# Preparing weights in two steps of the chunk loop instead of three, and summing the late gate rows earlier

**Profiler page.** How to read it: one execution, slowest core, us unless ns; L and a number is a source line. 1 busy time by engine, 2 the same in 40 slices (tenths; PEclk the granted TensorE clock), 3 DMA queues, 4 the chain that set the end, 5 groups by cost and what they waited for, 6 DMA issues and landing times. The chain is left out here.

```text
span 2782.3 us, 44947 instructions
## 1 busy us (share of the span) xinstructions
PE 2507.2 (90%) x17415; PEld 1544.9 (56%) x17415; DVE 1673.6 (60%) x3330; ACT 837.9 (30%) x1273; POOL 399.9 (14%) x385
## 2 busy tenths in 40 slices
PE   2699999969998999599959999999999968999998
PEld 0355545557776777445536666666666643444444
DVE  6446455536888786558857777777777755223222
ACT  2324333314434444134432223222222223111110
POOL 0123222300000000012232211222212200000000
PEclk6799999979999999699979999999999989999999
DMA  8334434271232410244312221222221226323321
GB/s 253 104 114 152 147 122 132 73 245 55 84 144 83 147 60 14 89 157 136 106 36 72 77 72 59 65 71 76 76 70 50 77 92 231 102 77 88 91 75 44
DMA packets 194611, 279.60 MB, mean 100 GB/s; under 512 B 16296, under 2 KB 131544, under 8 KB 192332
## 3 DMA queue, kind: packets, MB, share of 16 engines
q1 hardware_dynamic: 194517, 278.34, 31.5%
HBM read 203.02 MB, written 75.29 MB: 100 GB/s over the span
## 5 line engine op out<-in xcount | busy, mean ns | idle before, releaser
L326 PE MATMUL d_po<-d_w,d_a_parts 128*128 128x512 f16 x704 | 268.1, 381 | 27.6 <-DVE d_w L2851 27.0
L327 PE MATMUL d_po<-d_w,d_a_parts 128*128 128x512 f16 x704 | 267.9, 381 | 0.0
L328 PE MATMUL d_po<-d_w,d_a_parts 128*128 128x512 f16 x704 | 267.8, 380 | 0.0
L2375 PE MATMUL py<-h_parts,wide_weights 128*128 128x384 f16 (+1 forms) x792 | 246.4, 311 | 17.9 <-DVE u_p L2511 17.9
L2376 PE MATMUL py<-h_parts,wide_weights 128*128 128x384 f16 (+1 forms) x792 | 246.0, 311 | 0.0
L2377 PE MATMUL py<-h_parts,wide_weights 128*128 128x384 f16 (+1 forms) x792 | 246.0, 311 | 0.0
L326 PE MATMUL prj<-w_heads,h_parts_t 128*128 128x512 f16 x512 | 196.7, 384 | 10.8 <-DVE h_parts_t L943 5.4
L327 PE MATMUL prj<-w_heads,h_parts_t 128*128 128x512 f16 x512 | 196.2, 383 | 0.0
L328 PE MATMUL prj<-w_heads,h_parts_t 128*128 128x512 f16 x512 | 195.9, 383 | 0.0
L2838 DVE SCALAR_TENSOR_TENSOR d_out<-d_po,d_scale,g_p 128x1024 f32<-128x1024 f32 x16 | 20.5, 1283 | 287.4 <-PE d_po L328 287.4
L326 PE MATMUL m_prj<-m_h,w_heads 128*128 128x128 f16 (+1 forms) x1088 | 178.9, 217 | 12.7 <-DMA m_h<-h_parts 11.4
(11 more groups left out here) (455 smaller groups left out, 5652.1 us busy)
## 6 DMA issues: line engine op xcount, KB each, us to landing
C_new<-in_w_up_dram SPq DMA_DIRECT2D x11, 2048.0 KB, 7.7
u_raw<-in_w_up_dram SPq DMA_DIRECT2D x44, 512.0 KB, 5.8
d_a<-act_cols SPq DMA_DIRECT2D x15, 1408.0 KB, 7.4
act_cols<-u_a SPq DMA_DIRECT2D x44, 384.0 KB, 2.4
win_raw<-in_w_in_dram SPq DMA_DIRECT2D x8, 2048.0 KB, 14.9
win_raw<-in_w_ada_dram SPq DMA_DIRECT2D x8, 2048.0 KB
u_wd<-in_w_down_dram SPq DMA_DIRECT2D x22, 512.0 KB, 4.0
d_raw<-in_w_down_dram SPq DMA_DIRECT2D x11, 1024.0 KB, 7.1
```

Source lines behind the costliest of these rows:

```text
L326: nc.tensor.matmul(out, left[0], right[0], start=(k == 0), stop=False)
L327: nc.tensor.matmul(out, left[0], right[1], start=False, stop=False)
L328: return nc.tensor.matmul(out, left[1], right[0], start=False, stop=last)
L2375: nc.tensor.matmul(out, left[0], right[0], start=(start and k == 0), stop=False, skip_group_check=True)
```

**Old kernel.**

- median of 3 runs: 2782.95 us (2782.03 to 2784.18)
- profiled execution, its own time: 2784.18 us
- span of the profile: 2782.3 us
- busy share PE, DVE, ACT, POOL: 90%, 60%, 30%, 14%
- mean granted TensorE clock: 0.948
- retention stage, about: 100 to 605 us
- mLSTM stage, about: 605 to 1165 us

**Task.**

```python
mod = silu(c) @ w_ada + b_ada            # six pieces: sh1, sc1, g1, sh2, sc2, g2
h = rms_norm(x, norm1_w) * (1 + sc1) + sh1
rq, rk, rv, rg, mq, mk, mv, mo, mi, mf = split(h @ w_in)
# retention, chunk after chunk, 4 heads
s = einsum('bhtd,bhsd->bhts', qc, kc) * inner
o = einsum('bhts,bhse->bhte', s, vc) + einsum('bhtd,bhde->bhte', qc * qdec, S)
S = cdec * S + einsum('bhsd,bhse->bhde', kc * kdec, vc)
y_r = head_norm(o) * silu(rg)
# mLSTM, chunk after chunk, 4 heads: gates, running maximum, state C, normaliser n
x = x + g1 * (concat([y_r, y_m]) @ w_out)
```

**Modification.** In the retention stage a block of weights now takes two steps: the first finds the maximum, waits for it over partitions and sets the scale (find_scale); the second cuts. The loop over blocks covers steps 2 to 9, steps 10 to 13 are plain. The eight late pieces go with steps 2 to 9, one in each, and their sum on VectorE stands before the state update of the step instead of at its end. GpSimd's reduction stands at the end of the first step instead of behind sin_part in the second. In the mLSTM stage the blocks use the same find_scale, and both cuts move one step ahead, while GpSimd's program stays.

```diff
--- before.py
+++ after.py
@@ -295,12 +295,10 @@
         sp.wait_ge(self.lo_cut, b + 1)
         sp.dma_start(self.parts[b], self.cut[:]).then_inc(self.parts_free, 16)
 
-    def find_max(self, dve, b):
+    def find_scale(self, dve, b):
+        steps = Steps(dve, self.steps, 6 * b)
         dve.wait_ge(self.landed, 16 * b + 16)
         self.nc.vector.tensor_reduce(self.red[:, 0:1], self.raw[:], AX.XY, ALU.max, apply_absolute_value=True).then_inc(self.maxed, 1)
-
-    def set_scale(self, dve, b):
-        steps = Steps(dve, self.steps, 6 * b)
         dve.wait_ge(self.all_maxed, b + 1)
         power_of_two(self.nc, steps, self.red[:, 1:2], self.red[:, 2:3], self.red[:, 3:4], self.bits[:])
         self.nc.vector.tensor_copy(self.inv[:, bass.ds(b, 1)], self.red[:, 3:4]).then_inc(self.scaled, 1)
@@ -662,26 +660,25 @@
             step(3)
             save_late(1, 1)
             load_late(2, 0)
-            step(4)
             prep.store_parts(sp, 0)
             prep.load_raw(sp, 1)
             with sp.Fori(1, LATE // 2 - 1) as b:
-                step(3 * b + 2)
+                step(2 * b + 2)
                 save_late(2 * b, 0)
                 load_late(2 * b + 1, 1)
-                step(3 * b + 3)
+                step(2 * b + 3)
                 save_late(2 * b + 1, 1)
                 load_late(2 * b + 2, 0)
-                step(3 * b + 4)
                 prep.store_parts(sp, b)
                 prep.load_raw(sp, b + 1)
-            step(NCH - 5)
+            step(LATE)
             save_late(LATE - 2, 0)
             load_late(LATE - 1, 1)
-            step(NCH - 4)
+            step(LATE + 1)
             save_late(LATE - 1, 1)
-            step(NCH - 3)
             prep.store_parts(sp, 3)
+            with sp.Fori(LATE + 2, NCH - 2) as c:
+                step(c)
             load_rope(NCH - 1, P, (NCH - 1) * P)
             save_h(NCH - 1, P)
             norm.load_x(sp, io["x_sample"].rearrange("b s n -> (b s) n"), NCH, NS)
@@ -798,13 +795,10 @@
             pe.wait_ge(s["sc_here"], 1)
             step(1, P, P, P)
             step(2, P, P, P, 0)
-            step(3, P, P, P, 1, 1)
-            step(4, P, P, P, None, 2)
-            with pe.Fori(1, LATE // 2) as b:
-                step(3 * b + 2, P, P, P, 2 * b, 2 * b)
-                step(3 * b + 3, P, P, P, 2 * b + 1, 2 * b + 1)
-                step(3 * b + 4, P, P, P, None, 2 * b + 2)
-            step(NCH - 2, P, P, P, None, LATE)
+            with pe.Fori(1, LATE) as p:
+                step(p + 2, P, P, P, p, p)
+            with pe.Fori(LATE + 2, NCH - 1) as c:
+                step(c, P, P, P, None, LATE)
             step(NCH - 1, P, P, NS)
             last_step(NCH, P)
 
@@ -919,10 +913,14 @@
 
             norm.square(act, 2, P)
             step(1, P, P, P, P, qs_p)
-            with act.Fori(0, 4) as b:
-                step(3 * b + 2, P, P, P, P, qs_p)
-                step(3 * b + 3, P, P, P, P, qs_p)
-                step(3 * b + 4, P, P, P, P, qs_p, lambda: prep.cut_hi(act, b))
+            step(2, P, P, P, P, qs_p)
+            step(3, P, P, P, P, qs_p, lambda: prep.cut_hi(act, 0))
+            with act.Fori(1, 4) as b:
+                step(2 * b + 2, P, P, P, P, qs_p)
+                step(2 * b + 3, P, P, P, P, qs_p, lambda: prep.cut_hi(act, b))
+            step(10, P, P, P, P, qs_p)
+            with act.Fori(11, NCH - 2) as c:
+                step(c, P, P, P, P, qs_p)
             step(NCH - 2, P, P, P, NS, qs_p)
             step(NCH - 1, P, P, NS, 0, qs_p)
             decode_qk(NCH)
@@ -1025,13 +1023,13 @@
                 probs(c - 1, Ta, mask)
                 if Tn:
                     h_lo(c + 1, Tn)
+                if late:
+                    late_sum(*late, steps)
                 state(c - 1)
                 norm_y(c - 1, Ta, steps)
                 gate(c, T)
                 if Tnn:
                     norm.norm(dve, c + 2, Tnn)
-                if late:
-                    late_sum(*late, steps)
                 if between:
                     between()
 
@@ -1039,10 +1037,13 @@
             per, more = 1 + 3, 3
             step(1, P, P, P, P, Steps(dve, s["steps"], base.n), mask_p)
             with dve.Fori(0, 4) as b:
-                steps = Steps(dve, s["steps"], base.n + per + b * (3 * per + 2 * more))
-                step(3 * b + 2, P, P, P, P, steps, mask_p, lambda: prep.find_max(dve, b), (2 * b, 0))
-                step(3 * b + 3, P, P, P, P, steps, mask_p, lambda: prep.set_scale(dve, b), (2 * b + 1, 1))
-                step(3 * b + 4, P, P, P, P, steps, mask_p, lambda: prep.cut_lo(dve, b))
+                steps = Steps(dve, s["steps"], base.n + per + 2 * b * (per + more))
+                step(2 * b + 2, P, P, P, P, steps, mask_p, lambda: prep.find_scale(dve, b), (2 * b, 0))
+                step(2 * b + 3, P, P, P, P, steps, mask_p, lambda: prep.cut_lo(dve, b), (2 * b + 1, 1))
+            with dve.Fori(10, NCH - 2) as c:
+                steps = Steps(dve, s["steps"], base.n + (c - 1) * per + LATE * more)
+                step(c, P, P, P, P, steps, mask_p)
+                assert steps.n == per
             steps = Steps(dve, s["steps"], base.n + (NCH - 3) * per + LATE * more)
             step(NCH - 2, P, P, P, NS, steps, mask_p)
             step(NCH - 1, P, P, NS, 0, steps, mask_p)
@@ -1104,20 +1105,21 @@
 
             def step(c, T, Ta, Tnn, dec, between=None):
                 sin_part(c, T)
-                if between:
-                    between()
                 head_rstd(c - 1, Ta)
                 decay_k(c, T, dec)
                 gate_weight(c, T)
                 if Tnn:
                     norm.rms(pool, c + 2, Tnn)
+                if between:
+                    between()
 
             norm.rms(pool, 2, P)
             step(1, P, P, P, dec_p)
             with pool.Fori(0, 4) as b:
-                step(3 * b + 2, P, P, P, dec_p)
-                step(3 * b + 3, P, P, P, dec_p, lambda: prep.reduce(pool, b))
-                step(3 * b + 4, P, P, P, dec_p)
+                step(2 * b + 2, P, P, P, dec_p, lambda: prep.reduce(pool, b))
+                step(2 * b + 3, P, P, P, dec_p)
+            with pool.Fori(10, NCH - 2) as c:
+                step(c, P, P, P, dec_p)
             step(NCH - 2, P, P, NS, dec_p)
             step(NCH - 1, P, P, 0, dec_p)
             step(NCH, NS, P, 0, dec_s)
@@ -1538,8 +1540,8 @@
             step(1, P, P)
             with act.Fori(0, 2) as b:
                 step(4 * b + 2, P, P)
-                step(4 * b + 3, P, P)
-                step(4 * b + 4, P, P, lambda: prep.cut_hi(act, b))
+                step(4 * b + 3, P, P, lambda: prep.cut_hi(act, b))
+                step(4 * b + 4, P, P)
                 step(4 * b + 5, P, P)
             with act.Fori(10, NCH) as c:
                 step(c, P, P)
@@ -1724,11 +1726,11 @@
             step(1, P, P, Steps(dve, s["steps"], base.n))
             with dve.Fori(0, 2) as b:
                 steps = Steps(dve, s["steps"], base.n + (4 * b + 1) * per)
-                step(4 * b + 2, P, P, steps, lambda: prep.find_max(dve, b))
+                step(4 * b + 2, P, P, steps, lambda: prep.find_scale(dve, b))
                 find_max(4 * b)
-                step(4 * b + 3, P, P, steps, lambda: prep.set_scale(dve, b))
+                step(4 * b + 3, P, P, steps, lambda: prep.cut_lo(dve, b))
                 find_max(4 * b + 1)
-                step(4 * b + 4, P, P, steps, lambda: prep.cut_lo(dve, b))
+                step(4 * b + 4, P, P, steps)
                 find_max(4 * b + 2)
                 step(4 * b + 5, P, P, steps)
                 find_max(4 * b + 3)
```

**Outcome.** New time over old: 1.0163, so slower.

The changed kernel takes 2827.8 us (median of 4 runs, 2827.31 to 2828.34) against 2782.5 us before (4 runs): a ratio of 1.0163, 95% interval 1.0145 to 1.018. It is slower by 45 us. Busy times hardly moved (TensorE 2507.2 us before, 2513.2 us after); the 45 us are idle time and a lower clock of TensorE.

The account below looks back on a forecast made before the run. TensorE was taken to set the pace in retention, VectorE in mLSTM, both held up by GpSimd's reduction: 2783 + 26 + 13 = 2822 us. Predicted 2820 us, likely 2800 to 2838 us; slower by over 0.2% at 0.90.

Parts of the forecast that it names:

- Forecast +26 us: Retention loop: four stalls of 7.4 us, 30 us in all, less about 4 us of bank waits, net +26 us.
- The reduction would be done some 9 us behind the maximum: Retention, GpSimd: maximum there at about 276.6 us, reduction done at 285.44 us, some 9 us that VectorE waits.
- The way back would take 6.5 us: Retention, four times: GpSimd needs an estimated 6.5 us after the reduction before sin_part, so sines come at about 294.5 us.
- TensorE would wait about 10 us for its output products: Retention, four steps: probs come at 296.6 us, TensorE needs them at 289.24 us; 7.4 us each.
- TensorE's waits for the late weights would be contained: Retention: late wait of about 2.6 us in those four steps is contained in the 7.4 us, as the late sum comes earlier.
- those for the bank of the transposes shrink by 4 us: Retention, TensorE: waits for the bank that the late sum frees shrink by about 4 us of 6.2 us.
- Forecast +13 us: mLSTM loop, twice: maximum known at 707.0 us, GpSimd done at 713.52 us; 6.5 us each, +13 us.
- The reading held: mLSTM loop: VectorE sets the pace, taking token_cols at 711.23 us with no idle time before it, so no slack.
- The way to the other side: Both loops: short way back, reduction starts at once; stalls almost vanish, 15.3 us of late waits go; about 2768 us; faster 0.05.
- the gain of the late sum: Retention, TensorE: late wait of about 2.6 us in four steps contained; bank waits shrink by about 4 us of 6.2 us.

**Why the prediction was right, and where its terms were off.**

**The main cause.** The change costs 45 us because GpSimd stands idle for about 6 us before each maximum over partitions (the passage in) and for about 7 us before its next ordinary operation (the way back), and the change put these gaps in front of the work that sets the pace. With that reduction replaced by an ordinary operation, so that each partition kept its own scale, and all waits kept, the kernel took 2773.5 us, 54 us less than the changed one (2827.8) and less than the one before (2782.5). The prediction named this cause, both stages and the sign, and gave 2820 us.

**The retention stage.** Forecast +26 us, measured +25.9 us, but by terms that are each off, so that this close agreement is luck. By the experiments the sum is: the late sum moved ahead of the state update, alone, -15.5 us; packing into two steps, about +3.9 us (384.7 us with the ordinary operation against 380.8 us); VectorE's wait for the reduction, about +1.1 us (385.8 against 384.7); GpSimd's way back ahead of the sines (the products with the sine table, which VectorE's rotation needs), +36.4 us (422.2 against 385.8, with the sines put ahead of the reduction). This last term is more than the whole loss of the stage; 28.6 us of it are waits of TensorE, the rest is put down to its clock. The split holds in this order only. With the sines first VectorE still waits 6.56 us for the reduction, but TensorE only 1.3 us: the rest of that wait is covered by TensorE's own work, and the way back, which comes on top, has no such cover.

- *The reduction would be done some 9 us behind the maximum.* It was done 6.5 us behind it. What was mis-sized rests on one row: 9 us held a carrier addition of 1.11 us and a gap of 7.32 us, the longest of the four in that stage (6.01, 7.32, 7.18 and 6.80 us). In the changed kernel they were 0.18 and 5.9 us. VectorE was idle there, but that its work had made the gap longer is not shown: with only the late sum moved, VectorE was at work and three of the four gaps were 5.8 to 6.0 us.
- *The way back would take 6.5 us*, an estimate between two gaps of 11.96 and 9.07 us, the second of which waited for something else. Ahead of the sines it took 7.2 to 7.7 us (29.8 us in four steps).
- *TensorE would wait about 10 us for its output products in each of four steps, 7.4 us net of the wait for the late weights.* It waited 8.45 us (33.8 us in four).
- *TensorE's waits for the late weights would be contained, and those for the bank of the transposes shrink by 4 us.* They went from 9.1 to 0.3 and from 6.2 to 1.4 us. With the late sum moved in the kernel before, which then took 2767.2 us, the first went to nothing and the second to 3.2 us; the gain is that part's own, and not an effect of longer steps.
- *The clock* was no term of the sum. The waits add up to 33.8 - 8.8 - 4.8 = +20.2 us; 5.7 us are left of 25.9. They are in the main where TensorE is slow after it stood still. Stretches of the changed kernel, with TensorE's, its weight loads', VectorE's, ScalarE's and GpSimd's busy time, granted clock, DMA share and GB/s:

```profile
262.00:270.00 8.00, 7.80 (x46) 3.02 (x44) 2.30 (x8) 0.07 (x1) 0.38 (x1) 1.00 0.00 0
270.00:274.00 4.00, 0.00 (x0) 0.00 (x0) 0.00 (x0) 4.00 (x2) 0.40 (x1) 0.82 0.00 0
274.00:277.00 3.00, 0.00 (x0) 0.00 (x0) 0.81 (x2) 0.59 (x1) 2.08 (x2) 0.50 0.00 0
277.00:279.00 2.00, 0.82 (x4) 0.85 (x5) 2.00 (x3) 0.00 (x0) 0.00 (x0) 0.50 0.10 30
279.00:282.00 3.00, 3.00 (x16) 3.00 (x16) 2.86 (x5) 0.00 (x0) 0.00 (x0) 0.50 0.65 198
282.00:285.00 3.00, 3.00 (x17) 2.00 (x17) 1.68 (x8) 1.61 (x3) 0.00 (x0) 0.87 0.42 156
285.00:288.00 3.00, 3.00 (x16) 1.37 (x14) 1.75 (x11) 0.69 (x2) 2.09 (x2) 1.00 0.00 0
```

TensorE is idle from 270 to 278 us, the granted clock falls to 0.50 (1.2 GHz), and the output products that it waited for run at that level. The group ends where the next projection starts, in the changed kernel and in the same step of the kernel before:

```profile
283.12 0.38 PE L324 MATMUL prj<-w_heads,h_parts_t 128*128 128x512 f16 x1
...
291.91 0.38 PE L326 MATMUL prj<-w_heads,h_parts_t 128*128 128x512 f16 x1
```

It takes 4.94 us (278.18 to 283.12 us) against 2.67 us (289.24 to 291.91 us). The four such groups took 4.26, 4.94, 5.17 and 5.25 us, 8.9 us more than before. Against that two late products, which ran slow behind their waits in the kernel before, took 2.2 us less; so the clock is worth 6.7 us by this count, and 5.7 us as what is left of the sum. With the sines ahead of the reduction the four groups took 2.75 us each. The stretch from 150 to 450 us, in the changed kernel and in the one with the sines first:

```profile
150.00:450.00 300.00, 264.48 (x1443) 146.66 (x1442) 159.16 (x325) 96.34 (x177) 73.89 (x64) 0.94 0.46 151
...
150.00:450.00 300.00, 292.19 (x1643) 158.73 (x1642) 175.89 (x361) 111.69 (x211) 90.53 (x74) 1.00 0.47 156
```

The granted clock was 0.94 in the first and 1.00 in the second. The Trainium skill, "TensorE: Matmul & The Clock Gate", Part 1, says that TensorE's clock is at half unless activity releases it; these stretches agree.

**The mLSTM stage.** Forecast +13 us: two waits of 6.5 us on a VectorE without slack. Measured +13.6 us between the landmarks, with waits of 13.1 us in all. With this stage alone put back the kernel took 2811.9 us and the stage 16.0 us less than changed; the same code took 480.0 to 483.3 us in three runs, so the price is 13.6 to 16.8 us by the whole stage. Much of that spread is one step near its end, where the program is the same: it took 31.4 and 31.5 us in the kernels before and changed, and 28.2 us with this stage put back or with the late sum moved alone. Without that step the price is 12.7 to 13.5 us. The reading held: what decided was that VectorE took the next work with no idle time before it.

**The way to the other side** was told as 2768 us, if GpSimd's way back were short and its reduction began at once. With an ordinary operation in place of the reduction the kernel took 2773.5 us, so that bound was well placed, and the gaps decided.

**The last 5 us** of the 45 (2.3 us ahead of step 2 of retention, 0.8 us between the stages, 2.3 us behind mLSTM) lie where the program is the same; the seven kernels differ there by as much. That the forecast came close (2820 for 2827.8) owes something to offsetting errors: the waits were sized too long, the gain of the late sum too small (14.4 us for 15.5), and the clock and the packing were left out.

**What to carry to other kernels.**

Before a wait is put inside a step, ask what the engine that is waited for must do in front of its answer and behind it: here the reduction itself took 0.38 us, the passage to it 6 us and the way back 7 us, and what stood behind it in program order paid the most. With that work, the sines, put ahead of the reduction, the kernel took 2789.6 us instead of 2827.8. So put the work that others need ahead of such an operation, and put its wait directly on it, with nothing ordinary between, so that the passage runs while its input is made: that took the changed kernel to 2803.8 us. The two were not run together. A change of several parts should be priced part by part: moving the late sum alone made the kernel before faster, to 2767.2 us, and was buried under the rest.

**What the runs showed of the hardware that was not expected.**

- GpSimd's way back to an ordinary operation costs somewhat more than the passage in: 6.7 to 7.8 us behind the reductions that stand ahead of the sines, over three kernels. Behind the reduction ahead of the retention loop 12.0 to 14.0 us passed in the seven kernels, with no wait seen; why this one is longer stays open.
- The passage in took 5.7 to 6.0 us at all six reductions of the changed kernel, and up to 7.3 us in the retention stage of the kernel before. The Trainium skill, "GPSIMD Engine Reference", section 2.1, gives about 6 us for the first call of a freshly loaded kernel, with no visible instruction; the trace agrees in size (5.92 us), and here it was paid at every one of the six reductions, with ordinary operations between one and the next.
- Without the carrier addition between the wait and the reduction, the gap ahead of the reduction began right behind an ordinary operation, 5.1 us ahead of the maximum, and was 8.85 us long in retention (35.6 us in four steps), against 5.9 us when it began with the maximum. The maximum lay 5.1 us behind the start in all four, so the runs can't tell whether the gap is longer from its start or in part waits for the maximum. In the mLSTM stage, where GpSimd's last ordinary operation ended 8.3 us ahead of the maximum, the reduction began 0.14 us behind it.
- Behind a stand of 8.33 us, and of 5.43 us in the kernel without the carrier, the first pair of TensorE's output products took 0.77 us instead of 0.38 us, and the whole group 4.94 and 4.98 us instead of 2.67 us.
